# A decoder layer on eight cores: last memory sums ahead of filler steps, output projection by column halves, two weights copied at later uses

**Trace summary.** The page is one execution under the profiler, slowest core; times in us unless marked ns, Lnnn a source line. Parts: engine busy times, 40 slices in busy tenths (PEclk is TensorE's granted clock), DMA queues, the critical chain, the costliest instruction groups (busy, mean ns, idle before and its releaser), DMA issues.

```text
span 2230.6 us, 35995 instructions; the slowest of 8 cores (2214.4 to 2230.6 us)
## 1 busy us (share of the span) xinstructions
PE 2045.6 (92%) x10576; PEld 983.6 (44%) x10784; DVE 1112.1 (50%) x2103; ACT 1030.4 (46%) x2197; POOL 150.1 (7%) x247
## 2 busy tenths in 40 slices
PE   5877889989999999999899998999999999999898
PEld 2433344444444444444444444444454444444443
DVE  4465345553554635446366535556355544445434
ACT  3453254434555456554443444444555436554312
POOL 2000001000000000000000000000000000000000
PEclk9899999999999999999999999999999999999999
DMA  9879859998487632336234632336233352334343
GB/s 191 146 143 209 167 94 183 185 220 214 104 202 188 207 131 87 123 107 227 102 124 151 216 134 99 129 123 219 95 113 138 137 189 90 131 112 144 114 151 114
DMA packets 98243, 331.91 MB, mean 149 GB/s; under 512 B 7480, under 2 KB 57032, under 8 KB 70544
## 3 DMA queue, kind: packets, MB, share of 16 engines
q0 software_dynamic: 78544, 243.62, 42.8%
q1 hardware_dynamic: 19520, 85.98, 11.3%
HBM read 331.75 MB, written 50.33 MB: 171 GB/s over the span
## 4 chain that ended last, share of the span: by engine, by line
PE 73%; DMA 9%; DVE 6%; ACT 6%; issue 6%; ACTq 0%; SPq 0%; DVEq 0%; POOLq 0%
PE pbank L882 18%; PE pbank L874 17%; PE pbank L717 8%; PE pbank L755 4%; PE pbank L845 4%; PE pbank L853 4%; PE pbank L765 4%; PE pbank L866 4%; PE pbank L721 4%; DMA sb_wsl<-w_in 2%; DMA wcopy<-sb_VA 2%; PE pbank L711 2%; DMA sb_wsl<-w_up 1%; DVE sb_hAC L1081 1%; DMA sb_wsl<-w_out 1%
## 5 line engine op out<-in xcount | busy, mean ns | idle before, releaser
L953 ACT ACTIVATE sb_PT<-pbank 128x512 bf16<-128x512 f32 (+3 forms) x640 | 327.9, 534 | 418.1 <-DVE pbank L1135 337.0
L874 PE MATMUL pbank<-sb_hAC,sb_wsl 128*128 128x512 bf16 (+2 forms) x2077 | 447.7, 360 | 15.0 <-DVE sb_hAC L1081 6.6
L874 PEld LDWEIGHTS pbank<-sb_hAC,sb_wsl 128*128 128x128 bf16 x2112 | 196.7, 98 | 225.5 <-issue 22.9
L882 PE MATMUL pbank<-sb_wsl,sb_big 128*128 128x512 bf16 x1124 | 268.5, 381 | 11.3 <-DVE sb_big L1234 5.4
L1222 DVE SCALAR_TENSOR_TENSOR sb_x<-pbank,sb_stat,sb_x 128x512 f32<-128x512 f32 x256 | 191.2, 748 | 164.5 <-PE pbank L882 162.3
L1234 DVE TENSOR_TENSOR sb_big<-sb_rtmp 128x512 bf16<-128x512 bf16 x256 | 108.7, 425 | 302.6 <-ACT sb_rtmp L1026 302.2
L1026 ACT ACTIVATE sb_rtmp<-pbank 128x512 bf16<-128x512 f32 x256 | 152.1, 597 | 176.4 <-PE pbank L874 168.2
L755 PE MATMUL pbank<-sb_QTx,sb_KTx 73*128 73x512 bf16 (+3 forms) x640 | 224.4, 352 | 4.4 <-ACT sb_rlx L1019 1.5
L765 PE MATMUL pbank<-sb_PT,sb_VA 128*128 128x512 bf16 (+3 forms) x603 | 209.9, 350 | 10.8 <-ACT sb_PT L953 10.5
L882 PE MATMUL pbank<-sb_kmT,sb_big 128*128 128x512 bf16 x876 | 206.2, 380 | 1.2
L717 PE MATMUL pbank<-sb_hAC,sb_wsl 128*128 128x512 bf16 x781 | 183.4, 389 | 20.6 <-DMA sb_wsl<-w_in 17.5
(11 more groups left out here) (161 smaller groups left out, 2274.6 us busy)
## 6 DMA issues: line engine op xcount, KB each, us to landing
sb_wsl<-wcopy POOLq DMA_DIRECT2D x139, 1024.0 KB, 5.3
sb_kmT<-wcopy POOLq DMA_DIRECT2D x43, 1024.0 KB, 5.4
wcopy<-sb_wsl SPq DMA_DIRECT2D x18, 1024.0 KB, 8.0
out<-sb_x SPq DMA_DIRECT2D x32, 512.0 KB, 6.6
sb_x<-x SPq DMA_DIRECT2D x28, 512.0 KB, 9.1
sb_xt<-x SPq DMA_DIRECT2D x27, 512.0 KB, 6.0
sb_wsl<-w_in POOLq DMA_DIRECT2D x13, 1024.0 KB, 22.5
sb_wsl<-w_up POOLq DMA_DIRECT2D x12, 1024.0 KB, 16.3
```

The costliest lines, as they stand in the source:

```text
L874: i = e.matmul(bank[:, c0:c1], wk[:, k, cb * 128:(cb + 1) * 128], hAC[:, HC, k, c0:c1], start=k == 0, stop=k == 7)
L882: i = e.matmul(bank[:, :], big[:, k, tsl], wk[:, k, :], start=k == 0, stop=k == 7)
L953: e.activation(PT[:, j.n % 4, j.c:512], bank[:, j.c:512], AF.Exp).then_inc(S["ex.act"], 1)
```

**Old kernel.**

| What | Value |
|---|---|
| Time, median of 3 runs | 2228.22 us (2227.87 to 2235.17) |
| The profiled execution, its time / its span | 2232.19 us / 2230.6 us |
| Cores' spans in it | 2214.4 to 2230.6 us |
| TensorE, matmuls | 2045.6 us busy, 92% |
| VectorE / ScalarE | 1112.1 us, 50% / 1030.4 us, 46% |
| Chain that ended last | TensorE 73%, DMA 9%, VectorE 6%, ScalarE 6%, issue 6% |

**Computes.**

```python
h = rms_norm(x, norm_mix)                       # x: 16 x 2048 x 1024
qa, ka, va, qg, kg, vg, glr, rg = split(h @ w_in)      # w_in: 1024 x 3088
o_a = moba_attention(qa, ka, va, rp_table)      # 8 heads of 64, own block + top 3
o_g = rms_norm(gla_chunked(qg, kg, vg, log_a), g_norm) * silu(rg)   # 4 heads
x = x + concatenate([o_a, o_g]) @ w_out         # 1024 x 1024
h = rms_norm(x, norm_xattn)
s = einsum('bthd,bmhd->bhtm', h @ w_xq, kx) / 16       # 4 heads, 256 memory tokens
p = softmax(s)
x = x + einsum('bhtm,bmhd->bthd', p, vx) @ w_xo
x = x + square(relu(rms_norm(x, norm_mlp) @ w_up)) @ w_down   # hidden 4096
out = rms_norm(x, norm_final)
```

**Patch.** Three edits. In `cross` the filler steps that stood ahead of the last head's sums come behind them, as four attention steps and one linear step in place of (2, 1) ahead and (1, 1) behind. For all groups but the last, the output projection takes the first 512 columns for all four token tiles and then the second 512 (`op_columns`), and the transposes (`norm2`) of the third and fourth tile go behind the second and fourth product of the next projection. And the slabs of w_in are stored at their third and fourth use in place of the second and third, those of w_out at their third and fourth in place of the first and second; until then they are read from float32. One load of a constant (`gfin`) is issued at another job.

```diff
@@ slab
-        at = row % 2 + (1 if name == "w_in" else 0)
+        at = row % 2 + (2 if name in ("w_in", "w_out") else 0)
         self.slabs.append((key, row if uses > at else -1, uses == at))
@@ cross
                 xs(h + 1)
-            else:
-                slot(2, 1)
             P.add("xl", bank=P.pool(), frees=("xln.act",), h=h, **b)
-            slot(1, 1)
+            slot(1 if h < 3 else 4, 1)
@@ new
+    def op_columns(ws, ci):
+
+        b = dict(s=ci // NG, g=ci % NG)
+        for c in range(2):
+            for t in range(TT):
+                P.add("op", bank=P.pool(), frees=("op.dve",), w=ws[c], t=t, c=c, **b)
+                if c:
+                    if t >= 2:
+                        norm2(1, HC, t - 2)
+                    norm1("op", b["s"], b["g"], t)
@@ the loop over passes
-            for _ in residual("op", ws, ci, 1):
-                pass
-            waits = [3]
+            if i < ngrp:
+                op_columns(ws, ci)
+                waits = [None, 2, None, 3]
+            else:
+                for _ in residual("op", ws, ci, 1):
+                    pass
+                waits = [3]
@@ TensorE, op
-                        if j.t == 0 and j.c == 0:
+                        if j.n % 8 == 0:
@@ SyncE
-                elif j.kind == "rp" and j.n == 0:
-                    e.wait_ge(S["rp.pe"], 1)
+                elif j.kind == "lr" and j.n == 1:
+                    e.wait_ge(S["lr.pe"], 2)
                     e.dma_start(out=gfin[:], in_=gfin_d).then_inc(S["gfin"], 16)
```

**Effect.** Slower: a run takes 0.65% more time than it did.

The change makes the kernel slower. The ratio of its time to that of the kernel before is 1.0065, with a 95% interval of 1.0044 to 1.0086: about 2243 us against 2228.22 (the median of five executions). The forecast was 2213 us, with a range of 2196 to 2230.

A forecast was written before the change was run, and what follows sets the result against it. TensorE was taken as the limit, busy 92% of the span and holding 73% of the chain. The sum was 2228 - 12 (memory attention) - 9 (pass 1 output projection) + 6 (float32 slabs) = 2213 us, range 2196 to 2230.

The forecast's parts named there:

- Moving the sums ends the wait before xo and gives back 12 us: Memory attention: last head's sums chain ends about 4 us sooner, winning 1.5 us a group with the clock, 12 us in all.
- some wait returns: Memory attention: part of the wait won before xo comes back as attention waiting for its own exponentials; no separate size given.
- the 4.8 us of xo at sb_PT: Before the first xo product TensorE waits for the last head's normalised probabilities: 16.3 us for sb_big and 4.8 for PT.
- The reading came from pass 5: Pass 5: TensorE idles 4.19 us before xo; last sums at 1340.16, their logarithm reached by ScalarE only at 1347.48.
- The clock: TensorE can lose to a halved clock behind an idle time; the 1.5 us a group and 9 us gains include it.
- The w_out wait of pass 1 goes, 9 us: Pass 1 output projection: 7.9 us wait for w_out's second half all but vanishes, four stores leave; 9 us with the clock.
- the steady passes stay level with the column order: Steady groups: first transposes have less cover, so about 1.5 us of wait appears where 1.4 us disappears behind gate projections.
- Ten more float32 slabs cost 6 us: Passes 2 to 4: ten more slabs come from float32, landing 18.6 to 22.9 us against 5.4 to 9.9; adds 6 us.
- The way to the other side: Passes 2 and 3: float32 loads fall behind 7 us a slab, stall five by 5 us each: 2232 us; slower 0.08.

**Why the prediction was wrong.**

The main cause is the place of the last memory head's sums. Moved ahead of the filler steps, with four attention steps and one linear step behind them, they alone make the kernel slower by a ratio of 1.0068 (1.0045 to 1.0090), about 15 us; put back in the changed kernel, they leave 1.0015 (0.9999 to 1.0030) of its 1.0065. Some 6 of the 15 us come only with the new weights: with three attention and two linear steps behind the moved sums, one execution took 2236.07 us, and the cores' median span in its profile is 8.2 us above that of the kernel before (2228.1 and 2219.9), where four and one gives 14.5 above.

- *Moving the sums ends the wait before xo and gives back 12 us.* This is the step that failed, and by its sign: it took the gain at one place for the whole. At that place it was right. With the sums alone moved, the xo stage of passes 1 to 7 became 12.2 us shorter (172.8 to 160.6, sums of the cores' medians). The sum counted only this and wrote "some wait returns" with no term of its own for it. What returned was larger: the memory scores' stage (xs) became 15.8 us longer (194.0 to 209.8), and the MLP 10.3 (1013.5 to 1023.8). In waits of TensorE over the run (median of the cores): the products with V waited 7.0 us more for their exponentials (10.5 to 17.5), the scores 9.9 us more (0.2 + 1.5 to 7.5 + 4.1), and the linear attention's transposes of khT 8.2 more. Of the 13.3 us that the profile of this kernel is longer (mean of the cores), 10.1 are idle time of TensorE.
- *The row that was read.* The forecast added the 4.8 us of xo at sb_PT to the wait that the move would end. sb_PT holds the exponentials of the block attention and xo doesn't read it; by the kernel, xo waits there for a bank that such an exponential still reads. It fell to 3.0 us, and a new wait of xo for the memory sums' own logarithm came, 0.3 to 3.3 us. So the three together fell from 21.4 to 11.2 us in the changed kernel.
- *Why it returns.* ScalarE and VectorE take their work in the order of the jobs. The pair of logarithm and exponential that was moved went ahead of the exponentials that the attention steps behind it need, and VectorE's multiply of 1.29 us went ahead of a reduction that ScalarE waits for. In pass 6 the batch of exponentials started 6.9 us after the third head's logarithm, where it had been 4.1, and TensorE stood 3.72 us for it, where it had been 1.85. With heads three and four in direct succession on one buffer, ScalarE also stood 1.00 us until VectorE had read it. With a second buffer the ratio fell from 1.0068 to 1.0012; of the gain, 5.4 us came from the filled passes and 5.0 from the last one, and TensorE's 3.72 us stayed. So the buffer is shown to be a part of the loss. The filled passes stay 8.5 us above the kernel before, with the new weights a part of it; that the rest comes from the order of ScalarE's work is read from the traces, and no run shows it by itself. The Trainium skill, Perfetto Trace Analysis, section Optimization Strategy, says that the same gap repeating for a stretch on the engine that should be saturated can mean that there isn't room for the next tile, by the count of buffers or the sizes of tiles. The trace agrees in part: with the second buffer the scores' wait for the sums' logarithm fell from 4.1 to 1.5 us, and their wait for exponentials stayed at 7.5.
- *One group stood for all.* The reading came from pass 5, where xo waited 4.19 us. Passes 2, 3, 6 and 7 have more attention steps for each slot, and xo waited hardly at all for the sums there before (at most 1.4 us at sb_big on any core in pass 3, 0.7 us in pass 7, nothing or 0.2 us in the others), so little could be won, and each lost 3.1 to 5.2 us. Another 2.8 us of the 16.3 stood in the last pass, which has no filler steps. The total of 16.3 us in 11 waits, longest 4.7, already said that the wait sat in few passes.
- *The clock.* In pass 7 of the changed kernel (core 4) the granted clock is 1.00 from 1862 to 1868 us, with a wait of 1.67 us at its end, and 0.72 from 1868 to 1874; one xs of eight products takes 3.47 us there and not 1.89. TensorE's two levels are 2.4 and 1.2 GHz, and 1.89 us is a row at the upper one. After a wait of 1.73 us for the exponentials, it is 0.66 from 1882 to 1887. In the kernel before the same stretch stayed at 1.00, though a wait of 1.66 us stands there too; so the one wait doesn't explain the fall, and what did stays open. It is the smaller part of the loss: from before to the changed kernel TensorE's busy time rose by 4.8 us and its idle time by 12.0 (mean of the cores).
- *The extra weights.* Four and one in place of three and two shift all filler steps a little. By themselves they left the kernel level (1.0000, 0.9990 to 1.0010), though khT's waits rose to 11.6 us: they made the MLP 6.6 us longer and xo 9.4 shorter. Behind the moved sums they won 7.0 us at xo, and cost 5.6 in xs and 10.4 in the MLP.
- *The w_out wait of pass 1 goes, 9 us.* Right in direction, and too small. The forecast gave it to the column order and to stores that leave this stretch. The changed kernel reached pass 1's memory attention 12.7 us earlier (274.6 - 261.9). The later stores alone do 14.6 us and the column order alone 5.2, so the column order wasn't needed for it. That the steady passes stay level with the column order, as forecast, held: 0.7 us more in the output projection, 0.6 to 0.9 less behind it.
- *Ten more float32 slabs cost 6 us.* Mis-sized. Between pass 1's and pass 3's memory attention the later stores alone fall from 14.6 us ahead to 12.4 us behind (813.0 - 800.6, median of the cores), so the price is about 27 us, and alone they make the kernel slower (1.0079, 1.0050 to 1.0108). With the column order beside them the price is 11 us (14.0 ahead to 3.0 ahead). The forecast looked at w_in. With the later stores alone, core 2's waits are at w_out, 10.2, 6.3 and 7.1 us; five other cores wait for w_in in pass 2 as well, 5.7 to 12.3 us. In pass 2 every slab ahead of w_out had become a float32 one too, and w_out's two loads landed after 26.6 and 16.6 us in the changed kernel. The Trainium skill, DMA: Bandwidth & Descriptors, section Issuing engines are not separate DMA queues, says that transfers started by ScalarE, SyncE or GpSimd run on the same 16 DMA engines and interleave. The trace agrees, with a DMA share of 1.03 from 450 to 500 us, while the slabs' stores are issued by SyncE and their loads by GpSimd. Together with the column order, which puts four products of 1.73 us between the two halves, the stores' net is 0 to 3 us of loss. Alone the column order wins 2 to 6 us (2225.07 and 2225.69 us against a median of 2231.4 of the kernel before beside it, without an interval).
- *The way to the other side.* The forecast named late float32 slabs as its strongest rival, with 2232 us, and gave a slower kernel a chance of 0.08. That cost was real and larger than thought, but in the whole change it was met by its own gain in pass 1 and by the column order. The rival that came true, that attention would wait for ScalarE because of the moved work, had neither a time nor a chance.

**What to carry to other kernels.**

When work is moved in a list that several engines follow in order, look on each engine at what now stands behind it. The gain is read at the wait that ends; the price is read at the first consumer of whatever was overtaken, here the exponentials of the filler steps. Price it in the fullest pass, not only in the one that shows the wait best.

Moving stores away from a crowded stretch moves the crowd: count the source bytes of the reads that replace the copies, and find the slab that comes last in that stretch.

**What the runs showed that was not expected.**

The sums of two memory heads on one buffer, with nothing between them, held ScalarE for 0.52 to 1.49 us each time (6.0 us over the run in six waits). One of the six, 1.49 us in the last pass, stands in the kernel before too, and doubling the buffer shortened xo of that pass from 20.9 to 17.6 us. The kernel before with the second buffer alone wasn't run, so whether the buffer would make it faster is open.

The parts don't add up one by one: later stores alone +0.79%, column order alone slightly faster, both together +0.15%, and with the sums +0.65% where sums alone are +0.68%.
